# Streaming encoder layer on eight cores: the own tokens' columns of x loaded in one transfer behind the key phase, and late modulation work moved between engines

### What does this kernel compute?

```python
mod = silu(c) @ w_ada + b_ada                      # one vector for the prompt, one for the sample
sh1, sc1, g1, sh2, sc2, g2 = split(mod, 6)
h = x * (1 + sc1) + sh1
z = h @ w_in                                       # q, k, v of attention and of mLSTM, gates
ya = local_attention(...)                          # 16 heads, window 128
hm, C, n, m = mlstm_chunkwise(...)                 # 4 heads, qk 128, v 256
yb = sigmoid(og) * head_norm(hm)
merged = sigmoid(ga) * (ya @ w_proj_a) + sigmoid(gb) * (yb @ w_proj_b)
x = layer_norm(ALPHA * x + g1 * (merged @ w_out))
h = x * (1 + sc2) + sh2
u = h @ w_up + b_up                                # then a causal conv of width 3, split (a, g)
x = layer_norm(ALPHA * x + g2 * ((a * gelu(g)) @ w_down))
```

### Which lines change?

- Columns 896 to 1055 of all eight x tiles come in one transfer, issued behind the last x tile. ScalarE (tiles 0 to 3) and VectorE (tiles 4 to 7) scale and shift them in one operation each for prompt and sample; the passes of the key phase end at column 896.
- The gate products wait for these; GpSimd's load of late tile 0 waits until six shift tiles are used, and its loads of three gate panels come behind late tile 21 in place of 19.
- VectorE does two extra halves in unit KT + 1 of attention in place of four; one of the others stands in the loop over the second output projection.
- In the closing LayerNorm GpSimd subtracts the mean from and scales the last pair of tiles.

The list of semaphore names, which also gains `ln_r` and `ln_g`, is left out.

```diff
@@ -369,9 +369,11 @@
                     sp.dma_start(wk[:, k:k + 2, :], io["w_k"][:, k:k + 2, :]).then_inc(wk_in[k], 16)
                 if k == 0:
                     sp.dma_start(xh[:, 0, 0:J0 * P], io["x"][:, 0, 0:J0 * P]).then_inc(x_in[0], 16)
-                    sp.dma_start(xh[:, 0, J0 * P:], io["x"][:, 0, J0 * P:]).then_inc(S["late_in"], 16)
+                    sp.dma_start(xh[:, 0, J0 * P:JT * P], io["x"][:, 0, J0 * P:JT * P]).then_inc(S["late_in"], 16)
                 else:
-                    sp.dma_start(xh[:, k, :], io["x"][:, k, :]).then_inc(x_in[k], 16)
+                    sp.dma_start(xh[:, k, 0:JT * P], io["x"][:, k, 0:JT * P]).then_inc(x_in[k], 16)
+                    if k == KT - 1:
+                        sp.dma_start(xh[:, :, JT * P:NX], io["x"][:, :, JT * P:NX]).then_inc(x_in[0], 16)
                     wait(sp, S["shd_used"], k - 4)
                     sp.dma_start(shift_tile(k - 1), io["w_adaT"][k - 1]).then_inc(sh_in[(k - 1) % 4], 16)
             sp.wait_ge(S["shd_used"], KT - 4)
@@ -419,8 +421,8 @@
                 i, m = LATE[q]
 
                 wait(pool, S["ada_used"], ada_freed(q))
-                if q in (1, 3):
-                    pool.wait_ge(S["shd_used"], (KT - 1, KT)[q // 2])
+                if q in (0, 1, 3):
+                    pool.wait_ge(S["shd_used"], (KT - 2, KT - 1, KT, KT)[q])
                 pool.dma_start(ada[:, ADA_SLOT[q], :], io["w_adaT"][i * KT + m]).then_inc(ada_in2[ADA_SLOT[q]], 16)
 
             def gate2_load(n):
@@ -437,7 +439,7 @@
                         pool.wait_ge(S["gs_rdy"], n - 3)
                         gate2_load(n)
                 ada_load(q)
-                if q == 19:
+                if q == 21:
                     pool.wait_ge(S["ml_ops"], 1)
                     pool.wait_ge(S["gs_rdy"], KT)
                     for n in range(3):
@@ -464,6 +466,12 @@
                 nc.gpsimd.tensor_tensor(act[:, i, :], cv[:, 2 * i % 4, :], cv[:, (2 * i + 1) % 4, :], ALU.mult).then_inc(S["act_rdy"], 1)
             pool.wait_ge(S["cs_done"], 2 * FT)
             pool.dma_start(io["cs_out"], cs[:, :, :, :]).then_inc(S["cs_out"], 16)
+            pair, wide = res[:, KT - 2:KT, HALO:NO], [P, 2, NO - HALO]
+            pool.wait_ge(S["ln_cc"], 2)
+            nc.gpsimd.tensor_tensor(pair, pair, lnc[:, HALO:NO].unsqueeze(1).to_broadcast(wide), ALU.subtract)
+            pool.wait_ge(S["ln_r"], 2)
+            pool.drain()
+            nc.gpsimd.tensor_tensor(pair, pair, lnr[:, HALO:NO].unsqueeze(1).to_broadcast(wide), ALU.mult).then_inc(S["ln_g"], 1)
 
         @block.tensor
         def _(pe):
@@ -563,7 +571,7 @@
 
 
             pe.wait_ge(S["wg_in"], 32)
-            pe.wait_ge(S["hs_rdy"], KT)
+            pe.wait_ge(S["h_rdy"], KT)
             for n in range(3):
 
                 wait(pe, S["kt_free"], n)
@@ -579,7 +587,8 @@
                         r = slice(32 * (k % 4), 32 * (k % 4) + 32)
                         last = mm(ps[r, 3, :], scp[:, k, :], wk[:, k, :], start=(k < 4), stop=(k >= 4), skip_group_check=True)
                     last.then_inc(S["ck_part"], 1)
-                    pe.wait_ge(S["hb_rdy"], KT)
+                    pe.wait_ge(S["hb_rdy"], KT + 4)
+                    pe.wait_ge(S["hs_rdy"], 4)
                 for k in range(KT):
                     r = slice(32 * (k % 4), 32 * (k % 4) + 32)
                     last = mm(ps[r, n, 0:NW], wg[:, k, :], xh[:, k, n * NW:(n + 1) * NW], start=(k < 4), stop=(k >= 4), skip_group_check=True)
@@ -907,9 +916,13 @@
 
                 a.wait_ge(S["shm_rdy"], i + 1)
                 a.wait_ge(S["hl_rdy"], i + 1)
-                a.wait_ge(S["hs_rdy"], i + 1)
-                A(xh[:, i, X_KV:TP], xh[:, i, X_KV:TP], ACT.Identity, bias=mod[:, 0, i, 0:1])
-                A(xh[:, i, TP:NX], xh[:, i, TP:NX], ACT.Identity, bias=mod[:, 0, i, 1:2]).then_inc(S["hb_rdy"], 1)
+                A(xh[:, i, X_KV:JT * P], xh[:, i, X_KV:JT * P], ACT.Identity, bias=mod[:, 0, i, 0:1]).then_inc(S["hb_rdy"], 1)
+
+            def own_in(i):
+
+                a.wait_ge(x_in[0], 32)
+                A(xh[:, i, JT * P:TP], xh[:, i, JT * P:TP], ACT.Identity, scale=mod[:, 1, i, 0:1], bias=mod[:, 0, i, 0:1])
+                A(xh[:, i, TP:NX], xh[:, i, TP:NX], ACT.Identity, scale=mod[:, 1, i, 1:2], bias=mod[:, 0, i, 1:2]).then_inc(S["hb_rdy"], 1)
 
             for k in range(KT):
                 a.wait_ge(wk_in[k if k < 2 else k // 2 * 2], 16)
@@ -923,11 +936,10 @@
                     A(h_hi[:, 0, J0 * P:], xh[:, 0, J0 * P:JT * P], ACT.Identity, scale=mod[:, 1, 0, 0:1]).then_inc(S["h0_rdy"], 1)
                 else:
                     A(h_hi[:, k % 2, :], xh[:, k, 0:JT * P], ACT.Identity, scale=mod[:, 1, k, 0:1]).then_inc(S["hh_rdy"], 1)
-                A(xh[:, k, TP:NX], xh[:, k, TP:NX], ACT.Identity, scale=mod[:, 1, k, 1:2]).then_inc(S["hs_rdy"], 1)
                 a.wait_ge(S["hh_rdy"], k + 1)
                 if k == 0:
                     a.wait_ge(S["h0_rdy"], 1)
-                A(xh[:, k, 0:TP], xh[:, k, 0:TP], ACT.Identity, scale=mod[:, 1, k, 0:1]).then_inc(S["h_rdy"], 1)
+                A(xh[:, k, 0:JT * P], xh[:, k, 0:JT * P], ACT.Identity, scale=mod[:, 1, k, 0:1]).then_inc(S["h_rdy"], 1)
                 if k >= 3:
                     shift_in(k - 3)
             def k_take(j):
@@ -940,9 +952,12 @@
                 k_take(j)
             shift_in(KT - 2)
             a.wait_ge(S["shd_used"], 6)
-            for j in range(3, JT):
+            k_take(3)
+            for i in range(4):
+                own_in(i)
+            shift_in(KT - 1)
+            for j in range(4, JT):
                 k_take(j)
-            shift_in(KT - 1)
             a.wait_ge(S["gshift_rdy"], 1)
             A(sg2[:, 0, 0:1], ps[:, 0, NW:NW + 1], ACT.Copy)
             a.drain()
@@ -1225,7 +1240,10 @@
                 square(1, m)
             ln_act(1)
             for k in (0, 1, 2, 3, 4, 6):
-                a.wait_ge(S["ln_t"], KT // 2 + k // 2 + 1)
+                if k < 6:
+                    a.wait_ge(S["ln_t"], KT // 2 + k // 2 + 1)
+                else:
+                    a.wait_ge(S["ln_g"], 1)
                 A(res[:, k, HALO:NO], res[:, k, HALO:NO], ACT.Identity, scale=small[:, C_L2W + k:C_L2W + k + 1],
                   bias=small[:, C_L2B + k:C_L2B + k + 1]).then_inc(S["y_rdy"], 1)
 
@@ -1302,6 +1320,11 @@
             drain()
             V.tensor_copy(scp[:, :, :], mod[:, 0, :, 0:1].to_broadcast([P, KT, MQ]))
             dve.drain().then_inc(S["shb_rdy"], 1)
+            dve.wait_ge(x_in[0], 32)
+            for i in range(4, KT):
+                V.tensor_scalar(xh[:, i, JT * P:TP], xh[:, i, JT * P:TP], mod[:, 1, i, 0:1], mod[:, 0, i, 0:1], ALU.mult, ALU.add)
+                V.tensor_scalar(xh[:, i, TP:NX], xh[:, i, TP:NX], mod[:, 1, i, 1:2], mod[:, 0, i, 1:2], ALU.mult, ALU.add)\
+                 .then_inc(S["hs_rdy"], 1)
 
             count = {"half": 0}
 
@@ -1545,7 +1568,7 @@
                 else:
                     ada_half()
                 if u == KT + 1:
-                    for _ in range(4):
+                    for _ in range(2):
                         ada_half()
                 if u == 3:
 
@@ -1622,7 +1645,7 @@
             for i, (h, b) in enumerate(SAMPLE_BANKS):
                 dve.wait_ge(S["ns_rdy"], i + 1)
                 V.scalar_tensor_tensor(CS[:, h, :], CS[:, h, :], dec[:, h, 1:2], ps[:, b, 0:DV + 1], ALU.mult, ALU.add).then_inc(S["c_done"], 1)
-            while count["half"] < 2 * N_ADA:
+            while count["half"] < 2 * N_ADA - 1:
                 ada_half()
             gate2_half(0, 0)
             gate2_half(0, 1)
@@ -1643,8 +1666,10 @@
                 V.tensor_tensor(mtmp[:, :], own_bank(e), gt[:, 2, m, :], ALU.mult).then_inc(own_free[e % 2], 1)
                 drain()
                 V.tensor_tensor(mg[:, m, :], mg[:, m, :], mtmp[:, :], ALU.add).then_inc(S["mg_rdy"], 1)
-                if 1 <= m < 5:
-                    gate2_half((m + 1) // 2, (m + 1) % 2)
+                if m == 1:
+                    ada_half()
+                if 2 <= m < 6:
+                    gate2_half(m // 2, m % 2)
                 drain()
             dve.wait_ge(S["res_in"], 16)
 
@@ -1693,12 +1718,12 @@
                 dve.wait_ge(S["ln_cc"], ln + 1)
                 center(0)
                 dve.wait_ge(S["ln_s"], ln + 1)
-                V.reciprocal(lnr[:, c], lnr[:, c])
-                for k in range(0, KT, 2):
+                V.reciprocal(lnr[:, c], lnr[:, c]).then_inc(S["ln_r"], 1)
+                for k in range(0, KT - 2 * ln, 2):
                     drain()
                     V.tensor_tensor(res[:, k:k + 2, c], res[:, k:k + 2, c], lnr[:, c].unsqueeze(1).to_broadcast([P, 2, w]), ALU.mult)\
                      .then_inc(S["ln_t"], 1)
-                    if k + 2 < KT:
+                    if k + 2 < KT - 2 * ln:
                         center(k + 2)
 
             for m in range(KT):
@@ -1761,6 +1786,8 @@
             ln_vec(1)
```

(8 more changed lines are left out.)

### What did one profiled run look like?

How to read it: one execution, slowest core, us unless ns; L and a number is a source line. 1 busy time by engine, 2 the same in 40 slices (tenths; PEclk the granted TensorE clock), 3 DMA queues, 4 the chain that set the end, 5 groups by cost and what they waited for, 6 DMA issues and landing times.

```text
span 457.6 us, 8787 instructions; the slowest of 8 cores (449.0 to 457.6 us)
## 1 busy us (share of the span) xinstructions
PE 436.7 (95%) x3280; PEld 390.6 (85%) x3280; DVE 334.5 (73%) x804; ACT 164.1 (36%) x424; POOL 43.1 (9%) x153
## 2 busy tenths in 40 slices
PE   8999999999999999999999699999899999999991
PEld 6667758988997878998887489999799999999991
DVE  5577878889787867887885768865887777776515
ACT  3456666333665454143442131102432222230003
POOL 0000010000000100000011000000322222230000
PEclk9999999999999999999999599999999999999997
DMA  7999999565796585796679466998288988788811
GB/s 195 305 319 338 323 341 312 184 199 184 244 300 221 203 273 193 261 320 242 231 217 335 186 236 194 304 329 297 106 285 266 342 298 291 279 279 289 307 54 48
DMA packets 26054, 115.87 MB, mean 253 GB/s; under 512 B 3270, under 2 KB 7032, under 8 KB 17308
## 3 DMA queue, kind: packets, MB, share of 16 engines
q1 hardware_dynamic: 20484, 96.83, 63.3%
q0 software_dynamic: 4656, 16.87, 10.8%
q10 hardware_dynamic: 872, 1.62, 1.0%
HBM read 113.11 MB, written 2.20 MB: 252 GB/s over the span
## 4 chain that ended last, share of the span: by engine, by line
PE 80%; DMA 10%; DVE 5%; ACT 2%; DVEq 1%; issue 1%; SPq 0%; ACTq 0%
PE ps L501 54%; DMA ada_panel<-in_w_ada 5%; DMA ada_ring<-in_w_adaT 3%; PE ps L599 2%; PE ps L683 2%; PE ps L684 2%; DMA w_ring<-in_w_v 2%; PE ps L685 2%; PE ps L532 1%; PE ps L553 1%; PE ps L709 1%; PE ps L554 1%; PE ps L738 1%; PE ps L526 1%; PE ps L513 1%
## 5 line engine op out<-in xcount | busy, mean ns | idle before, releaser
L501 PE MATMUL ps<-x_then_h,w_ring 128*128 128x136 f32 (+2 forms) x736 | 100.8, 294 | 0.0
L501 PEld LDWEIGHTS ps<-x_then_h,w_ring 128*128 128x128 f32 x736 | 93.1, 191 | 7.1 <-issue 4.0
L501 PE MATMUL ps<-h,w_ring 128*128 128x136 f32 x672 | 78.1, 279 | 0.3 <-ACT u_rows L1207 0.3
L501 PEld LDWEIGHTS ps<-h,w_ring 128*128 128x128 f32 x672 | 77.9, 190 | 0.5 <-ACT u_rows L1207 0.5
L1315 DVE CUSTOM_DVE_ANT_0 ada_prod<-ada_ring,silu_bc 128x1024 f32<-128x1024 f32 x48 | 58.6, 1220 | 10.8 <-DMA ada_ring<-in_w_adaT 8.4
L501 PE MATMUL ps<-ffn_act,w_ring 128*128 128x134 f32 x352 | 40.5, 277 | 0.0
L501 PEld LDWEIGHTS ps<-ffn_act,w_ring 128*128 128x128 f32 x352 | 40.4, 189 | 0.0
L1207 ACT ACTIVATE u_rows<-ps,ffn_consts 128x136 f32<-128x136 f32 x44 | 16.3, 374 | 59.1 <-PE ps L501 57.2
L424 POOL DMA_DIRECT2D ada_ring<-in_w_adaT x24 | 12.8, 536 | 225.3 <-DVEq L1319 164.6
L1182 ACT ACTIVATE squares<-residual 128x136 f32<-128x136 f32 (+1 forms) x16 | 5.1, 316 | 62.5 <-DVEq L1659 62.5
L553 PE MATMUL ps<-w_key_hi,h_hi 128*128 128x512 f32 x56 | 23.8, 425 | 0.2 <-ACT h_hi L925 0.2
(11 more groups left out here) (371 smaller groups left out, 781.6 us busy)
## 6 DMA issues: line engine op xcount, KB each, us to landing
w_ring<-in_w_own SPq DMA_DIRECT2D x68, 1024.0 KB, 6.2
ada_ring<-in_w_adaT POOLq DMA_DIRECT2D x24, 512.0 KB, 7.7
ada_panel<-in_w_ada SPq DMA_DIRECT2D x8, 512.0 KB, 10.6
w_ring<-in_w_v SPq DMA_DIRECT2D x8, 512.0 KB, 7.9
x_then_h<-in_x SPq DMA_DIRECT2D x7, 528.0 KB, 12.5
w_ring<-in_x_tok SPq DMA_DIRECT2D x8, 448.0 KB, 6.5
shift_k<-in_w_adaT SPq DMA_DIRECT2D x4, 512.0 KB, 13.6
ada_panel<-in_w_adaT SPq DMA_DIRECT2D x4, 512.0 KB, 13.5
```

What stands on the lines that cost most here:

```text
L501: last = mm(out, ring[:, s % NS, col:col + P], x, start=(k == 0), stop=(k == kts - 1))
```

### How long did it take before?

| | us |
|---|---|
| time, median of 3 runs | 460.42 (460.13 to 460.99) |
| the profiled execution | 459.47 |
| its span, slowest core (core 6) | 457.6 |
| spans of cores 0 to 7 | 451.8, 457.4, 455.1, 452.7, 456.3, 452.3, 457.6, 449.0 |
| PE busy on core 6 | 436.7 (95%) |
| VectorE (DVE) busy | 334.5 (73%) |
| ScalarE (ACT) busy | 164.1 (36%) |
| GpSimd (POOL) busy | 43.1 (9%) |
| the chain that ended last | PE 80%, DMA 10%, DVE 5%, ACT 2% |

### What was expected?

TensorE bounds the kernel nearly everywhere (95% busy). Core 6 gains 8.4 + 1 - 0.5 + 0.8 = 9.7 us, but slowest core 2 only about 5, so the longest span falls 8 us; predicted time 452.5 us, range 448 to 458.

### Did it help?

Change in run time: -1.1%.

The changed kernel takes 0.9892 of the time before (95% interval 0.9857 to 0.9928): 455.59 and 456.88 us against 460.13 to 462.9 us, some 5 us less (3.3 to 6.6 us by the interval, from two executions of the changed kernel). The profiled execution took 456.88 us, 2.6 us less than the profiled one before. Its slowest core is now core 3, at 454.8 us; before, the cores lay between 449.0 and 457.6 us.

The account below looks back on a forecast made before the run.

Parts of the forecast that it names:

- main cause: Behind attention: VectorE's halves, one waiting 5.39 us for its tile, delay the copy for TensorE's mLSTM scores; 8.4 us on core 6.
- The forecast of 8.4 us for core 6: Behind attention: TensorE idling of 3.78 and 1.13 us plus about 3.5 us lost to low clock would go.
- that of 3 to 6 us for the others: Behind attention: cores with a shorter wait than core 6 would gain 3 to 6 us.
- the forecast's sum: Whole span of core 6: 8.4 + 1 - 0.5 + 0.8 = 9.7 us gained.
- took core 2 as the slowest: Whole span: core 2, at 455.1 us, gains about 5 us and sets the longest span, some 449.5 us.
- taken as filling slack: Before the second output projection: the returning 1.22 us half roughly fills its slack.
- one scaling and subtraction off VectorE's chain: Closing LayerNorm: the fourth scaling of a tile pair, with its subtraction, leaves VectorE's chain (0.44 us each), worth 0.8 us.
- The expected 1 us: Key phase: x transfers shrink by 160 of 1056 columns; of 2.1 us panel lateness, 1 us comes back.
- The forecast's 0.5 us for the last gate products: Key phase: moved columns give VectorE about 2 us of work, which may hold the last gate products by 0.5 us.

### Why was the prediction right in its main cause and too high in its gain?

The forecast was 452.5 us, 8 us less, within 448 to 458 us; it came out near 455.7 us (0.9892 of 460.7 us). Faster was right, the main cause was right, and the size was too large by about 3 us.

**The main cause: the stall behind attention.** VectorE worked on modulation halves placed ahead of a copy that TensorE's mLSTM scores need, and one of them waited 5.39 us for its weight tile. On core 6 TensorE then idled 3.78 and 1.13 us, and behind that its granted clock was 0.50 (the level of 1.2 GHz) and 0.61 over 8 us. With the change the stage from the first mLSTM scores to the second output projection takes 39.5 us on every core in place of 40.6 to 46.9 us. With the halves and loads alone put back as they were, the changed kernel takes 1.001 (0.999 to 1.0029) of the time before: without this part there is no gain. With these two edits alone in the kernel before, the longest span falls by 4.4 us, from 460.8 to 456.4 us on the mean of seven executions each: it is enough for most of the gain. Fewer halves alone bring the stage to 40.0 us, an earlier tile alone to 40.4 us, both to 39.5 us: the tile was late because three gate panels were issued before it, and it hurt because the copy stood behind it.

The forecast of 8.4 us for core 6 measured 7.4 us, and that of 3 to 6 us for the others 1.1 to 5.2 us. On core 6 the stage also holds a new wait of 0.84 us, told below, so the removed stall itself was worth 8.2 us there. Over the whole span core 6 gained 4.6 us (457.6 to 453.0 us) where the forecast's sum had 9.7 us: 2.0 us went on the way to the attention scores.

**On the mean of the cores** the stall gave 3.6 us and the earlier gate products 0.9 us; 1.0 us went on the way to the attention scores, 0.7 us behind the second output projection, 0.1 us behind that and 1.5 us in the last stage. The mean span fell only from 454.0 to 452.9 us, but the slowest from 457.6 to 454.8 us, since the stall had been unequal. The forecast took core 2 as the slowest after the change, let it gain about 5 us and put it at some 449.5 us (455.1 less 5 is 450.1). This step failed: the stall of core 2 was worth 2.4 us, and its span fell by 2.1 us to 453.0 us. The slowest are cores 3 and 4 at 454.8 and 454.7 us, and core 3 had been one of the short ones, at 452.7 us.

**The half moved behind the stall was taken as filling slack.** It was thought to fit, with its 1.22 us, roughly into the slack in front of the second output projection. It does not: TensorE waits 0.84 us for the first tile of the head outputs, a wait of 0.8 us that the kernels with the moved halves have and the kernel with the moved loads alone has not. The forecast also left out that the other moved half lengthens the loop over that projection, which takes 15.5 in place of 14.8 us.

**The end.** The forecast took one scaling and subtraction off VectorE's chain, 0.8 us. It was worth nothing: 7.57 us from VectorE's last residual to its last instruction before and after, since two VectorE operations beside GpSimd's stretch by 0.45 and 0.4 us. With the old LayerNorm end in the changed kernel the time is 0.9878 (0.985 to 0.9906) of before, no worse than with the new one. The Trainium skill, GPSIMD Engine Reference, Specifications, says that GpSimd shares its SBUF interfaces with VectorE, with contention for VectorE instructions in a 2-port mode or with two SBUF inputs. The trace agrees: the scaling has two SBUF inputs and went from 0.44 to 0.83 us.

**The key phase.** The expected 1 us is there: gate products begin at 59.4 in place of 60.3 us on the mean of the cores, and 0.8 to 1.4 us sooner than with the old key phase wherever both ran on one chip. The forecast's 0.5 us for the last gate products is 0.2 us. That 1.0 us goes back on the way to the attention scores can't be laid to the new key phase as a whole. This stage took 132.1 us on the mean with the old and with the new key phase on one chip, 131.9 and 131.7 us on another, and 0.5 to 0.6 us more with the new one on a third. TensorE's wait there for the low part of the state product, up to 1.1 us in the changed kernel, is up to 2.2 us in kernels with the old key phase. Only a wait for a projected tile that ScalarE copies (0.4 to 0.7 us, on a few cores) is found with the new key phase alone. On cores 0 and 3 one panel still came 1.8 us late in the changed kernel; on core 3 the clock was 0.84 and then 0.73 in the 8 us around it.

By itself the key phase part gains nothing: with it alone in the kernel before, the longest span is 460.7 us against 460.8 us. The stage with the stall takes 44.6 and 44.2 us in the two kernels that have the new key phase and the stall, and 43.1 and 43.0 us in the two with the old one, which is about where its microsecond goes. In the changed kernel it is needed all the same: with the old key phase put back the gain is down to 0.9967 (0.995 to 0.9985), though the stall is gone on every core. The largest part of this loss that the stages show, 1.9 us on the mean of the cores, is in the last stage.

**The stores.** No term of the forecast stood for them. From VectorE's last instruction to the end a core took 3.2 to 4.4 us before and takes 3.6 to 6.7 us now, 5.90 us on the slowest core and 6.69 us on core 4. In the changed kernel with the old key phase it is 5.6 to 7.8 us. That is the largest part of what was missing: 1.5 us on the mean of the cores, and 2.5 us between the slowest core now (5.90 us) and the slowest before (3.41 us). It isn't GpSimd's new part: with the old end the last stage is as long, 53.5 us.

The traces say when it happens. Take the cores in neighbouring pairs, 0 and 1, 2 and 3 and so on, and the distance between the ends of VectorE's last instructions, each counted from its own core's start:

| pair | before: apart, us | before: to the end, us | changed: apart, us | changed: to the end, us |
|---|---|---|---|---|
| 0, 1 | 6.1 | 3.7, 3.2 | 2.6 | 4.7, 4.3 |
| 2, 3 | 3.0 | 3.8, 4.4 | 1.8 | 5.9, 5.9 |
| 4, 5 | 3.6 | 3.9, 3.5 | 0.4 | 6.7, 6.7 |
| 6, 7 | 8.5 | 3.4, 3.3 | 4.0 | 3.6, 3.6 |

The kernel before, the changed kernel and the eight experiments have 38 such pairs. In 14 the two cores are within 2.0 us of each other, and they take 4.6 to 7.8 us to the end; in the other 24 they are 2.3 to 8.5 us apart, and take 3.2 to 4.7 us. In the changed kernel with the old key phase all four pairs lie within 1.6 us. Closeness of other cores does not do it: before the change cores 1 and 6 ended VectorE's work 0.02 us apart, and took 3.2 and 3.4 us. So the stores are slow where the two cores of a pair store at nearly the same time, and the stall had kept most pairs apart. This is read from the traces and not shown by an experiment that moves one core of a pair alone; it also takes the cores' starts as one moment, which the profile doesn't show, and what a pair shares is not seen in it.

### What carries over to other kernels?

Look in an engine's ordered list for work that waits for a load and stands ahead of what the bounding engine needs: its wait cost twice here on core 6, once as idling and once as clock. On several cores the slowest sets the time, so ask what a change does to the spread and which core is slowest after it, and give the stores at the end a term of their own: a change that makes neighbouring cores end together may lengthen them, here from 3.4 to 5.9 us on the slowest core. Work handed to GpSimd next to a busy VectorE has to be charged for what it adds to VectorE's own operations; here the whole saving of 0.87 us was given back. And the worth of one part may hang on another: the key phase part alone gained nothing, and without it most of the gain was lost.

### What the hardware did that was not expected

- Four stores of 134 KB each, the same in every kernel, moved at 137 GB/s with the DMA engines at 0.46, or at 77 GB/s with them at 1.11, and the time from VectorE's last instruction to the end ranged from 3.2 to 7.8 us. Where the two cores of a pair (0 and 1, 2 and 3 and so on) ended VectorE's work within 2.0 us of each other it was 4.6 us or more, everywhere else 4.7 us or less; by what mechanism is open.
- At the end nothing moves for a while before the core ends: on core 7 about 1.4 us before the change (the last bytes near 447.6 us, the end at 449.0 us), and about 3 us in the changed kernel with the old key phase (453 to 456.1 us). The Trainium skill, DMA: Bandwidth & Descriptors, Anatomy of one DMA, puts most of the fixed cost of about 2 us of a transfer issued by GpSimd on the receipt of the write by the target memory. These stores are issued by SyncE; the trace shows a time without bytes on both sides of that figure, and no row shows its cause.
- A VectorE operation with one SBUF tensor input, 128 by 134 elements, went from 0.23 to 0.68 us beside a GpSimd operation of 0.74 us.
